# Feed-forward with taps read from PSUM, a ring of three down tiles, high parts made a round earlier and wide sums of squares

## Chip, cores and metric

The kernel runs on 8 cores of one Trainium2 chip. Every core works on its own 256 tokens of the 2048 and runs the same program; nothing is exchanged between cores. The metric is the device time of the slowest core in microseconds (us); the median of several runs is quoted.

## The reference, cut to what matters

One decoder layer: a mixer (convolution and attention) whose output goes through an output projection, and a gated feed-forward network. The change lies in what follows the mixer.

```python
x = x + mix @ w_o[l]                      # output projection
h = rmsnorm(x, g_ffn[l])                  # x * rsqrt(mean(x*x) + eps) * g
u = causal_dwconv(h @ w_up[l], w_ffn_conv[l])   # D_FF = 2816 columns twice, width 3
a, g = u[..., :D_FF], u[..., D_FF:]
x = x + (jax.nn.silu(g) * a) @ w_down[l]
return rmsnorm(x, g_final)
```

D_MODEL is 1024. Everything is float32.

## The kernel before

Activations lie transposed: channels on the 128 partitions, tokens along the free axis. A core holds Q = 258 tokens, its own 256 (OWN) and 2 before them for the convolution (HALO). The 1024 channels are C = 8 tiles.

**Split products.** A float32 operand is split into a high part (a copy in the format fp32r, made by ScalarE) and a low part (raw minus high, made by GpSimd for the weight slabs, by VectorE for everything else). One product is three matmuls: high by high, high by low, low by high (lines 84 to 86 in the helper `split_product`).

**Slabs.** A weight slab is 128 x 1024 elements (512 KB). `Slabs.load` has SyncE fetch it into one of RAW = 3 raw places, once the slab three before it has been split; `Slabs.high` (line 194) is ScalarE's copy and waits until the slab is loaded and until the matmuls on the slab that had its place four before are done (`mixed`, `raised`); `Slabs.low` (line 201) is GpSimd's subtraction, which raises `split`. There are PLACES = 4 places of high and low parts.

**mix_and_feed** is written as one program for each engine; every engine works in the order of the text, and semaphores join them.

- Output projection: 8 slabs, 192 matmuls. VectorE then forms `x1` (line 1696) in four pairs of channel tiles, ScalarE `h_hi` (line 1621), VectorE `h_lo` (line 1699). The norm's factor is not applied to h: it is applied to the result of the up-projection. ScalarE squares `x1`, VectorE adds the eight squares one after another (`add_square`, line 1691), and `sum_x1` sums over partitions with one float32 matmul with ones (line 1515). ScalarE's root and VectorE's reciprocal give `rstd_h`.
- Rounds f = 0 to 21. `up(f)` makes two tiles n = 2f and 2f+1 (the a half and the gate half), 24 matmuls each, in one of UP_BANKS = 4 PSUM banks. VectorE multiplies the tile by `rstd_h` into `z_sb` (line 1715); ScalarE makes the first of the three taps of the convolution (`u_sb`, line 1637); VectorE adds the other two (line 1723, four instructions for a pair of tiles). ScalarE applies silu to the gate half (line 1642), VectorE multiplies (`ff`, line 1729), ScalarE and VectorE split the product (`ff_hi` line 1646, `ff_lo` line 1732). The w_down tile of the round, 128 x 1024, is split by ScalarE and VectorE (`dn_hi` line 1597, `dn_lo` line 1735). `down(f)` is 24 matmuls that add up in banks 4 to 7.
- TensorE's order is up(0), up(1), up(2), down(0), up(3), down(1), ..., up(21), down(19), down(20), down(21) (DOWN_LAG = 2). `up_first` works through channel tiles 0 to 5 of both first tiles, then 6 and 7, then sum_x1.
- ScalarE's order in a round: two u_sb, two slab copies (for tiles 2f+4 and 2f+5), silu, ff_hi, dn_hi(f). VectorE's: two z, four taps, ff, ff_lo, dn_lo(f). GpSimd's: the low parts of the slabs. SyncE's: dn_raw(f), two slabs.
- The end: x2 = down result + x1 in 8 pieces (line 1739), their squares (line 1652), pair sums on GpSimd (line 1473), the sum over partitions on TensorE (line 1581), root, reciprocal, spread over partitions (line 1587), the last scaling (line 1748 on VectorE, line 1477 on GpSimd), and four stores of 256 KB from SyncE.

Of the kernel before, what the change touches and what calls it, by code (L numbers as in the profile page):

```python
# [1334 lines left out]
def mix_and_feed(nc, k, a, out, psum, slabs):  # L1335

    with ExitStack() as ctx:
        m = Memory(nc, ctx)
        dn_raw = m.sb("dn_raw", [P, 2, D])
        dn_hi = m.sb("dn_hi", [P, 2, D], F32R)  # L1340
        dn_lo = m.sb("dn_lo", [P, 2, D], F32R)
# [5 lines left out]
        x1_sq = m.sb("x1_sq", [P, Q])  # L1347
# [10 lines left out]
        z_sb = m.sb("z_sb", [P, 4, Q])  # L1358
# [13 lines left out]
        dn_loaded = m.sems("dn_loaded", 2)  # L1372
# [50 lines left out]
        LAST_PAIR = HEADS // 2 - 1  # L1423
        sum_ps = psum[:, 7, 0:Q]
# [9 lines left out]
        def _(sp):  # L1434
            def load_down(f):
                if f >= 2:
                    sp.wait_ge(dn_split, f - 1)
                sp.dma_start(dn_raw[:, f % 2, :], a["w_down"][f * P:(f + 1) * P, :]).then_inc(dn_loaded[f % 2], DMA)
# [12 lines left out]
            pieces = [(1, 2, 2), (1, 4, 2), (0, 0, OUT_ON_POOL), (1, 6, 2)]  # L1451
            for helper, c, n in pieces:
                sp.wait_ge(out_ready[helper], c + n - (OUT_ON_POOL if helper else 0))
                sp.dma_start(out[:, c:c + n, :], out_sb[:, c:c + n, :]).then_inc(out_stored, DMA)
            sp.wait_ge(out_stored, DMA * len(pieces))

        @block.gpsimd
        def _(pool):
# [11 lines left out]
            for c in range(0, C, 2):  # L1470

                pool.wait_ge(x2_squared, c + 2)
                g.tensor_tensor(sq[:, c, 0:OWN], sq[:, c, 0:OWN], sq[:, c + 1, 0:OWN], ALU.add).then_inc(x2_added, 1)
# [6 lines left out]
        def _(pe):  # L1480
# [47 lines left out]
            def up_first():  # L1528
# [9 lines left out]
                sum_x1()  # L1538

            def up(f):  # L1540
                for half in range(2):
                    n = 2 * f + half
                    pe.wait_ge(slabs.split, KV_SLABS + FIRST_UP + n + 1)
                    if n >= UP_BANKS:
                        pe.wait_ge(z_ready, n - UP_BANKS + 1)
                    else:
                        pe.wait_ge(x1_ready, n + 1)
                    up_tiles(n, range(C)).then_inc(raised, 1)

            def down(f):  # L1550
                pe.wait_ge(dn_split, f + 1)
                pe.wait_ge(ff_split, f + 1)
                if f == 0:
                    pe.wait_ge(rms_h_ready, 1)
                for c in range(C):
# [36 lines left out]
        def _(act):  # L1592
            def down_high(f):
                act.wait_ge(dn_loaded[f % 2], DMA * (f // 2 + 1))
                if f >= 2:
                    act.wait_ge(lowered, f - 1)
                nc.scalar.activation(dn_hi[:, f % 2, :], dn_raw[:, f % 2, :], ACT.Copy).then_inc(dn_hi_ready, 1)
# [20 lines left out]
            for pair in range(C // 2):  # L1618
# [6 lines left out]
                for c in (2 * pair, 2 * pair + 1):  # L1625
# [222 lines left out]
```

## Time and profile before

| | us |
|---|---|
| median of 3 runs | 631.53 (628.75 to 633.9) |
| profiled execution, its time | 630.61 |
| its span (core 4, the slowest; the others 620.0 to 627.0) | 628.9 |
| TensorE matmul busy in the span | 579.4 |
| VectorE busy | 430.6 |
| ScalarE busy | 307.2 |
| GpSimd busy | 281.2 |

The span is what one core shows between its first and last instruction; the time is 1.7 us longer. All rows below are of core 4. Busy shares say little here, since the stages have different limits: what counts is the order of events in the last 230 us. In the rows PE is TensorE (PEld its weight load), DVE is VectorE, ACT is ScalarE, POOL is GpSimd, SP is SyncE.

### The profile page before, as it was taken

What the parts mean: (1) busy time and instruction counts of PE and PEld (TensorE: products, weight loads), DVE (VectorE), ACT (ScalarE), POOL (GpSimd) and SP (SyncE); (2) the same over time, 40 slices, a digit from 0 to 9 for tenths busy, and PEclk for the clock granted to TensorE, in tenths of its full rate; (3) what the DMA queues carried; (4) which work ended last, traced back from release to release, by engine and by line L of the source; (5) the groups of instructions that cost most, each with busy time, mean ns of one, the idle gap of its engine ahead of it and who ended that gap; (6) DMA issues with size and microseconds to landing.
All of it is one profiled execution on the core that took longest, in us unless ns stands there. A gap on an engine that the chain in (4) does not pass through costs nothing. (4 is left out here: it accounts for less than half of the span.)

```text
span 628.9 us, 10975 instructions; the slowest of 8 cores (620.0 to 628.9 us)
## 1 busy us (share of the span) xinstructions
PE 579.4 (92%) x4244; PEld 547.5 (87%) x4244; DVE 430.6 (68%) x589; ACT 307.2 (49%) x501; POOL 281.2 (45%) x170
## 2 busy tenths in 40 slices
PE   7999999999999966989799999968999999999975
PEld 5789799899988966988798999968999999999965
DVE  2465766476537237788877975686788878887773
ACT  5636143143253322078856795635554454545542
POOL 4741020020046764257634563736555655566512
PEclk9999999999999977999989999989999999999996
DMA  8574441631636769969859952543555655566411
GB/s 224 163 220 169 167 168 68 195 150 58 235 96 180 211 173 207 216 170 208 198 123 213 276 116 75 182 186 125 177 174 169 195 179 183 160 183 190 146 35 67
DMA packets 50444, 104.23 MB, mean 166 GB/s; under 512 B 5404, under 2 KB 25532, under 8 KB 50236
## 3 DMA queue, kind: packets, MB, share of 16 engines
q1 hardware_dynamic: 50248, 103.52, 57.6%
q8 instruction: 34, 0.56, 0.4%
q14 instruction: 18, 0.15, 0.1%
q10 hardware_dynamic: 144, 0.00, 0.0%
HBM read 84.32 MB, written 19.19 MB: 165 GB/s over the span
## 5 line engine op out<-in xcount | busy, mean ns | idle before, releaser
L201 POOL TENSOR_TENSOR w_lo<-w_raw,w_hi 128x1024 fp32r<-128x1024 f32 (+1 forms) x72 | 179.8, 2514 | 160.2 <-ACT w_hi L194 149.9
L84 PE MATMUL psum<-h_hi,w_hi 128*128 128x258 f32 x352 | 102.8, 292 | 3.3 <-POOL w_lo L201 1.7
L85 PE MATMUL psum<-h_lo,w_hi 128*128 128x258 f32 x352 | 100.2, 285 | 0.0
L86 PE MATMUL psum<-h_hi,w_lo 128*128 128x258 f32 x352 | 99.8, 284 | 0.0
L194 ACT ACTIVATE w_hi<-w_raw 128x1024 fp32r<-128x1024 f32 (+1 forms) x72 | 73.3, 1049 | 39.6 <-PE psum L86 16.1
L1032 POOL TENSOR_TENSOR p_lo<-p_sb,p_hi 128x516 fp32r<-128x516 f32 x37 | 49.1, 1333 | 55.6 <-ACT p_hi L1173 55.2
L84 PEld LDWEIGHTS psum<-h_hi,w_hi 128*128 128x128 f32 x352 | 67.1, 191 | 7.2 <-POOL w_lo L201 5.0
L84 PE MATMUL psum<-w_hi,x_hi 128*128 128x260 f32 x256 | 73.2, 286 | 0.0
L86 PE MATMUL psum<-w_hi,x_lo 128*128 128x260 f32 x256 | 72.3, 283 | 0.0
L85 PE MATMUL psum<-w_lo,x_hi 128*128 128x260 f32 x256 | 72.1, 282 | 0.0
L85 PEld LDWEIGHTS psum<-h_lo,w_hi 128*128 128x128 f32 x352 | 67.4, 191 | 0.1
L86 PEld LDWEIGHTS psum<-h_hi,w_lo 128*128 128x128 f32 x352 | 67.3, 191 | 0.0
L476 POOL TENSOR_TENSOR k_lo<-k_f,k_hi 128x512 fp32r<-128x512 f32 (+1 forms) x20 | 24.8, 1240 | 87.3 <-ACT k_hi L591 87.3
L1167 ACT ACTIVATE p_sb<-psum 128x516 f32<-128x516 f32 x64 | 38.2, 598 | 33.6 <-PE psum L1085 29.7
L1559 PE MATMUL psum<-ff_hi,dn_hi 128*128 128x256 f32 x176 | 50.2, 285 | 4.6 <-DVE dn_lo L1735 4.6
L84 PE MATMUL psum<-x_hi,wk_hi 128*128 128x512 f32 x128 | 51.0, 399 | 3.4 <-DVE x_lo L662 3.4
L1253 DVE TENSOR_TENSOR run_max<-run_max,psum 128x516 f32<-128x516 f32 x56 | 38.6, 689 | 20.2 <-PE psum L1065 14.0
L1561 PE MATMUL psum<-ff_lo,dn_hi 128*128 128x256 f32 x176 | 50.1, 284 | 0.0
L1563 PE MATMUL psum<-ff_hi,dn_lo 128*128 128x256 f32 x176 | 49.9, 284 | 0.0
L85 PE MATMUL psum<-x_lo,wk_hi 128*128 128x512 f32 x128 | 49.9, 390 | 0.0
L86 PE MATMUL psum<-x_hi,wk_lo 128*128 128x512 f32 x128 | 49.8, 389 | 0.0
L1729 DVE TENSOR_TENSOR ff<-u_sb,s_sb 128x256 f32<-128x256 f32 x22 | 34.5, 1570 | 20.7 <-ACT s_sb L1642 20.7
(194 smaller groups left out, 1632.1 us busy)
## 6 DMA issues: line engine op xcount, KB each, us to landing
w_raw<-in_w_up SPq DMA_DIRECT2D x44, 512.0 KB, 4.5
dn_raw<-in_w_down SPq DMA_DIRECT2D x22, 512.0 KB, 4.4
v_d<-v_st SPq DMA_DIRECT2D x16, 512.0 KB, 2.8
w_raw<-in_w_own SPq DMA_DIRECT2D x16, 512.0 KB, 6.1
v_h<-v_d SPq DMA_DIRECT2D x8, 1024.0 KB, 9.9
x_raw<-in_x_chunks SPq DMA_DIRECT2D x15, 512.0 KB, 7.7
k_hi_d<-k_hi SPq DMA_DIRECT2D x16, 256.0 KB, 2.4
k_lo_d<-k_lo SPq DMA_DIRECT2D x16, 256.0 KB, 2.8
```

The lines of the kernel that those rows point to most:

```text
L84: nc.tensor.matmul(out, l_hi, r_hi, start=start and n == 0, stop=False)
L85: nc.tensor.matmul(out, l_hi, r_lo, start=False, stop=False)
L86: last = nc.tensor.matmul(out, l_lo, r_hi, start=False, stop=stop and n == len(parts) - 1)
L194: self.nc.scalar.activation(hi, raw, ACT.Copy).then_inc(self.hi_ready, 1)
L201: self.nc.gpsimd.tensor_tensor(lo, raw, hi.bitcast(F32), ALU.subtract).then_inc(self.split, 1)
L1032: g.tensor_tensor(p_lo[:, n % SPLIT_RING, :, :], p_sb[:, n % P_RING, :, :], p_hi[:, n % SPLIT_RING, :, :].bitcast(F32), ALU.subtract).then ...
L1167: nc.scalar.activation(p_sb[:, n % P_RING, :, :], score_ps(n), ACT.Exp).then_inc(exp_done, 1)
L1253: v.tensor_tensor(run_max[:, :, :], run_max[:, :, :], first_ps, ALU.max).then_inc(maxed, 1)
L1559: nc.tensor.matmul(to, dn_hi[:, f % 2, cols], ff_hi[:, f % 2, :], start=f == 0 and c % 2 == 0, stop=False, skip_group_check=True)
L1561: nc.tensor.matmul(to, dn_hi[:, f % 2, cols], ff_lo[:, f % 2, :], start=False, stop=False, skip_group_check=True)
L1563: end = nc.tensor.matmul(to, dn_lo[:, f % 2, cols], ff_hi[:, f % 2, :], start=False, stop=last, skip_group_check=True)
L1729: v.tensor_tensor(ff[:, f % 2, :], u_sb[:, 2 * f % 4, :], s_sb[:, f % 2, :], ALU.mult) \
```

## The change

- z stays in its PSUM bank: the multiplication by `rstd_h` writes back into the bank, and all three taps read it there. `z_sb` is gone. `up(f)` therefore waits, for its bank, until the taps of the tile four before are done (`convolved`), where it waited until z was copied out.
- dn_raw, dn_hi and dn_lo have three places instead of two. SyncE asks for down tiles 0 and 1 ahead of the first slabs of the rounds, then in each turn for two slabs and the down tile f+2.
- ScalarE's round has no slab copies between taps and silu: from round 1 on it is u_sb, u_sb, silu, ff_hi, dn_hi(f+1), and then the copies for tiles 2f+6 and 2f+7. The copies for tiles 4 and 5 come ahead of round 0, that for 6 between the taps and silu of round 0, that for 7 after dn_hi(0). VectorE makes dn_lo(f+1) where it made dn_lo(f), and both dn_lo(0) and dn_lo(1) in round 0.
- The squares of x1 are added in two wide instructions after all eight are there (1032 and 516 elements on each partition). Two matmuls with ones take the place of one, and they stand inside up(1), after the channel tiles 0 and 1 of tile 2.
- GpSimd makes the low part of slab 2 without a wait for VectorE (before: until all h_lo were done), and that of slab 3 after the wide sums.
- The end: x2 and its squares in pairs but for the last two tiles, whose squares go to TensorE without GpSimd's sum; the store of tiles 0 and 1 is issued by ScalarE instead of SyncE.

```diff
-        dn_raw = m.sb("dn_raw", [P, 2, D])          (dn_hi, dn_lo likewise)
+        dn_raw = m.sb("dn_raw", [P, DN_RING, D])    (DN_RING = 3)
+        LAST_GROUPS = [(c, 2) for c in range(0, C - 2, 2)] + [(C - 2, 1), (C - 1, 1)]
@@ SyncE
-                if f >= 2:
-                    sp.wait_ge(dn_split, f - 1)
+                if f >= DN_RING:
+                    sp.wait_ge(dn_split, f - DN_RING + 1)
...
+            for f in range(DN_RING - 1):
+                load_down(f)
             for f in range(F):
-                load_down(f)
                 for half in range(2):
                     slabs.load(sp, KV_SLABS + FIRST_UP + PLACES + 2 * f + half)
+                load_down(f + DN_RING - 1)
@@ GpSimd
             for n in range(PLACES):
-                pool.wait_ge(h_split, (2, 4, C, C)[n])
+                if n < 2:
+                    pool.wait_ge(h_split, 2 * n + 2)
+                elif n == PLACES - 1:
+                    pool.wait_ge(x1_added, 2)
                 slabs.low(pool, KV_SLABS + FIRST_UP + n)
@@ TensorE
             def sum_x1():
-                pe.wait_ge(x1_added, C - 1)
-                nc.tensor.matmul(h_sum_ps, ones[:, :], x1_sq[:, :], start=True, stop=True).then_inc(x1_summed, 1)
+                pe.wait_ge(x1_added, 2)
+                nc.tensor.matmul(h_sum_ps, ones[:, :], sq[:, 0, :], start=True, stop=False)
+                nc.tensor.matmul(h_sum_ps, ones[:, :], sq[:, 1, :], start=False, stop=True).then_inc(x1_summed, 1)
...
                     if n >= UP_BANKS:
-                        pe.wait_ge(z_ready, n - UP_BANKS + 1)
+                        pe.wait_ge(convolved, 4 * (f - UP_BANKS // 2) + 3 + half)
...
-                    up_tiles(n, range(C)).then_inc(raised, 1)
+                    up_tiles(n, range(2))
+                    if n == 2:
+                        sum_x1()
+                    up_tiles(n, range(2, C)).then_inc(raised, 1)
@@ ScalarE
             def down_high(f):
-                if f >= 2:
-                    act.wait_ge(lowered, f - 1)
+                if f >= DN_RING:
+                    act.wait_ge(lowered, f - DN_RING + 1)
...
+            for n in range(PLACES, PLACES + 2):
+                slabs.high(act, KV_SLABS + FIRST_UP + n)
             for f in range(F):
...
-                    nc.scalar.activation(u_sb[:, n % 4, :], z_sb[:, n % 4, HALO:Q], ACT.Copy,
+                    nc.scalar.activation(u_sb[:, n % 4, :], psum[:, n % UP_BANKS, HALO:Q], ACT.Copy,
...
-                for half in range(2):
-                    slabs.high(act, KV_SLABS + FIRST_UP + PLACES + 2 * f + half)
+                if f == 0:
+                    slabs.high(act, KV_SLABS + FIRST_UP + PLACES + 2)
...
-                down_high(f)
+                if f == 0:
+                    down_high(0)
+                    slabs.high(act, KV_SLABS + FIRST_UP + PLACES + 3)
+                if f + 1 < F:
+                    down_high(f + 1)
+                if f >= 1:
+                    for half in range(2):
+                        slabs.high(act, KV_SLABS + FIRST_UP + PLACES + 2 + 2 * f + half)
...
+            act.wait_ge(out_ready[0], OUT_ON_POOL)
+            act.dma_start(out[:, 0:OUT_ON_POOL, :], out_sb[:, 0:OUT_ON_POOL, :]).then_inc(out_stored, DMA)
@@ VectorE
-                for c in (2 * pair - 2, 2 * pair - 1):
-                    if c >= 1:
-                        add_square(c)
-            for c in (C - 2, C - 1):
-                add_square(c)
+            dve.wait_ge(x1_squared, C)
+            for n in (C // 2, C // 4):
+                v.tensor_tensor(sq[:, 0:n, :], sq[:, 0:n, :], sq[:, n:2 * n, :], ALU.add).then_inc(x1_added, 1)
+                if n == C // 2:
+                    dve.wait_ge(x1_added, 1)
...
-                    if n >= 4:
-                        dve.wait_ge(convolved, 4 * (f - 1))
-                    v.tensor_tensor(z_sb[:, n % 4, :], psum[:, n % UP_BANKS, 0:Q], rstd_h[:, :],
-                                    ALU.mult).then_inc(z_ready, 1)
+                    z = psum[:, n % UP_BANKS, 0:Q]
+                    v.tensor_tensor(z, z, rstd_h[:, :], ALU.mult).then_inc(z_ready, 1)
...
-                        v.scalar_tensor_tensor(u_sb[:, n % 4, :], z_sb[:, n % 4, HALO - back:HALO - back + OWN],
+                        v.scalar_tensor_tensor(u_sb[:, n % 4, :], psum[:, n % UP_BANKS, HALO - back:HALO - back + OWN],
...
+                for ahead in ((0, 1) if f == 0 else (f + 1,)):
+                    if ahead < F:
+                        down_low(ahead)
```

## Rows read from the trace of the kernel before

**Rows 1.** Busy time by window: engines, granted clock, DMA share, GB/s
```profile
610.00:620.00 10.00, 6.26 (x39) 5.96 (x37) 5.10 (x11) 5.93 (x13) 2.54 (x4) 0.83 0.01 2
```

**Rows 2.** Waits, 380 to 629 us: total us, times, longest
```profile
PE psum L1559 <- DVE dn_lo L1735: 4.6, 2, 3.1
PE psum L1515 <- DVE x_sq L1691: 4.3, 1, 4.3
```

**Rows 3.** Timeline, TensorE, round boundary: start us, us, instruction
```profile
484.35 0.28 PE L86 MATMUL psum<-h_hi,w_lo 128*128 128x258 f32 x1
...
487.57 0.28 PE L86 MATMUL psum<-h_hi,w_lo 128*128 128x258 f32 x1
...
490.41 0.28 PE L1563 MATMUL psum<-ff_hi,dn_lo 128*128 128x256 f32 x1
490.64 0.39 PE L84 MATMUL psum<-h_hi,w_hi 128*128 128x258 f32 x1
```

**Rows 4.** Timeline of ScalarE, VectorE and GpSimd, one round and the next z
```profile
486.10 0.91 ACT L1637 ACTIVATE u_sb<-z_sb,w_ffn_conv 128x256 f32<-128x256 f32 x2 [2.64 <-DVE z_sb L1715]
486.92 1.99 ACT L194 ACTIVATE w_hi<-w_raw 128x1024 fp32r<-128x1024 f32 x2
488.82 0.40 ACT L1642 ACTIVATE s_sb<-u_sb 128x256 f32<-128x256 f32 x1
490.90 0.42 ACT L1646 ACTIVATE ff_hi<-ff 128x256 fp32r<-128x256 f32 x1 [1.69 <-DVE ff L1729]
...
485.66 0.75 DVE L1715 TENSOR_TENSOR z_sb<-psum,rstd_h 128x258 f32<-128x258 f32 x2
489.25 1.62 DVE L1729 TENSOR_TENSOR ff<-u_sb,s_sb 128x256 f32<-128x256 f32 x1 [0.92 <-ACT s_sb L1642]
491.35 2.07 DVE L1732 TENSOR_TENSOR ff_lo<-ff,ff_hi 128x256 fp32r<-128x256 f32 x1 [0.48 <-ACT ff_hi L1646]
493.35 1.21 DVE L1735 TENSOR_TENSOR dn_lo<-dn_raw,dn_hi 128x1024 fp32r<-128x1024 f32 x1
494.49 0.74 DVE L1715 TENSOR_TENSOR z_sb<-psum,rstd_h 128x258 f32<-128x258 f32 x2
...
488.04 5.10 POOL L201 TENSOR_TENSOR w_lo<-w_raw,w_hi 128x1024 fp32r<-128x1024 f32 x2 [3.73 <-ACT w_hi L194]
```

**Rows 5.** Timeline of GpSimd and VectorE where x1 and h_lo begin
```profile
397.70 2.44 POOL L201 TENSOR_TENSOR w_lo<-w_raw,w_hi 128x1024 fp32r<-128x1024 f32 x1
398.62 0.76 DVE L1696 TENSOR_TENSOR x<-psum,x_own 128x258 f32<-128x258 f32 x2 [3.41 <-PE psum L86]
...
400.08 2.60 POOL L201 TENSOR_TENSOR w_lo<-w_raw,w_hi 128x1024 fp32r<-128x1024 f32 x1
400.35 2.62 DVE L1699 SCALAR_TENSOR_TENSOR h_lo<-x,g_ffn,h_hi 128x258 fp32r<-128x258 f32 x1
```

**Rows 6.** One line's instructions: count, ns min/median/max, first and last start
```profile
L1723 DVE SCALAR_TENSOR_TENSOR u_sb<-z_sb,w_ffn_conv,u_sb x88: 477/482/488, 423.5 to 609.1; 128x256 f32<-128x256 f32 x88
L1748 DVE SCALAR_TENSOR_TENSOR out_sb<-out_sb,g_final,psum x6: 473/473/479, 622.8 to 624.8; 128x256 f32<-128x256 f32 x6
```

**Rows 7.** Timeline, from the first slabs of up to the start of up(3)
```profile
407.25 2.52 POOL L201 TENSOR_TENSOR w_lo<-w_raw,w_hi 128x1024 fp32r<-128x1024 f32 x1 [0.76 <-DVE h_lo L1699]
...
419.05 1.07 PE L1515 MATMUL psum<-x_sq,ones 128*128 128x258 f32 x2 [4.30 <-DVE x_sq L1691]
...
425.76 1.28 ACT L1642 ACT_TABLE_LOAD   x1
...
437.62 0.39 PE L84 MATMUL psum<-h_hi,w_hi 128*128 128x258 f32 x1 [1.27 <-POOL w_lo L201]
```

**Rows 8.** DMA issues: count, KB each, median us to landing
```profile
w_raw<-in_w_up SPq DMA_DIRECT2D x44, 512.0 KB, 4.5
```

**Rows 9.** Timeline of the end, TensorE and GpSimd
```profile
617.73 0.84 PE L1581 MATMUL psum<-ones,sq 128*128 128x2 f32 x7
...
619.22 0.64 POOL L1473 TENSOR_TENSOR sq<-sq 128x256 f32<-128x256 f32 x1 [0.23 <-ACT sq L1652]
```

More of the change, by code:

```diff
@@ L1335, in mix_and_feed @@
 def mix_and_feed(nc, k, a, out, psum, slabs):
+    DN_RING = 3
     with ExitStack() as ctx:
         m = Memory(nc, ctx)
-        dn_raw = m.sb("dn_raw", [P, 2, D])
-        dn_hi = m.sb("dn_hi", [P, 2, D], F32R)
-        dn_lo = m.sb("dn_lo", [P, 2, D], F32R)
+        dn_raw = m.sb("dn_raw", [P, DN_RING, D])
+        dn_hi = m.sb("dn_hi", [P, DN_RING, D], F32R)
+        dn_lo = m.sb("dn_lo", [P, DN_RING, D], F32R)
         x_own = m.sb("x_own", [P, C, Q])
@@ L1446, in _ @@
                 slabs.load(sp, KV_SLABS + n)
+            for f in range(DN_RING - 1):
+                load_down(f)
             for f in range(F):
-                load_down(f)
                 for half in range(2):
                     slabs.load(sp, KV_SLABS + FIRST_UP + PLACES + 2 * f + half)
[L1451 to L1455, printed above, removed]
+                load_down(f + DN_RING - 1)
+            for c in range(OUT_ON_POOL, C, 2):
+                sp.wait_ge(out_ready[1], c + 2 - OUT_ON_POOL)
+                sp.dma_start(out[:, c:c + 2, :], out_sb[:, c:c + 2, :]).then_inc(out_stored, DMA)
+            sp.wait_ge(out_stored, DMA * (C // 2))
         @block.gpsimd
@@ L1469, in _ @@
                     slabs.low(pool, KV_SLABS + FIRST_UP + PLACES + 2 * f + half)
-            for c in range(0, C, 2):
-                pool.wait_ge(x2_squared, c + 2)
+            for c in range(0, C - 2, 2):
+                pool.wait_ge(x2_squared, c // 2 + 1)
                 g.tensor_tensor(sq[:, c, 0:OWN], sq[:, c, 0:OWN], sq[:, c + 1, 0:OWN], ALU.add).then_inc(x2_added, 1)
@@ L1557, in down @@
                     to, last = down_ps(c), f == F - 1
-                    nc.tensor.matmul(to, dn_hi[:, f % 2, cols], ff_hi[:, f % 2, :], start=f == 0 and c % 2 == 0,
+                    nc.tensor.matmul(to, dn_hi[:, dn, cols], ff_hi[:, f % 2, :], start=f == 0 and c % 2 == 0,
                                      stop=False, skip_group_check=True)
-                    nc.tensor.matmul(to, dn_hi[:, f % 2, cols], ff_lo[:, f % 2, :], start=False, stop=False,
+                    nc.tensor.matmul(to, dn_hi[:, dn, cols], ff_lo[:, f % 2, :], start=False, stop=False,
                                      skip_group_check=True)
-                    end = nc.tensor.matmul(to, dn_lo[:, f % 2, cols], ff_hi[:, f % 2, :], start=False, stop=last,
+                    end = nc.tensor.matmul(to, dn_lo[:, dn, cols], ff_hi[:, f % 2, :], start=False, stop=last,
                                            skip_group_check=True)
@@ L1576, in _ @@
                     down(f - DOWN_LAG)
-            for c in range(0, C, 2):
-                pe.wait_ge(x2_added, c // 2 + 1)
+            for c in (*range(0, C - 2, 2), C - 2, C - 1):
+                if c < C - 2:
+                    pe.wait_ge(x2_added, c // 2 + 1)
+                else:
+                    pe.wait_ge(x2_squared, C // 2 - 1 + c - (C - 3))
                 for t in range(OWN // P):
                     end = nc.tensor.matmul(o_sum_ps[:, t, :], sq[:, c, t * P:(t + 1) * P], ones[:, 0:2], start=c == 0,
-                                           stop=c == C - 2)
+                                           stop=c == C - 1)
             end.then_inc(x2_summed, 1)
@@ L1593, in down_high @@
             def down_high(f):
[L1594 to L1597 removed]
+                act.wait_ge(dn_loaded[f % DN_RING], DMA * (f // DN_RING + 1))
+                if f >= DN_RING:
+                    act.wait_ge(lowered, f - DN_RING + 1)
+                nc.scalar.activation(dn_hi[:, f % DN_RING, :], dn_raw[:, f % DN_RING, :],
+                                     ACT.Copy).then_inc(dn_hi_ready, 1)
             for to, half in (("num", 0), ("den", 1)):
@@ L1666, in _, with down_low @@
             v = nc.vector
+            def down_low(f):
+                dve.wait_ge(dn_hi_ready, f + 1)
+                v.tensor_tensor(dn_lo[:, f % DN_RING, :], dn_raw[:, f % DN_RING, :],
+                                dn_hi[:, f % DN_RING, :].bitcast(F32), ALU.subtract).then_inc(dn_split, 1)
             dve.wait_ge(sums_placed, 2)
@@ L1733, in _ @@
                                 ALU.subtract).then_inc(ff_split, 1)
-                dve.wait_ge(dn_hi_ready, f + 1)
-                v.tensor_tensor(dn_lo[:, f % 2, :], dn_raw[:, f % 2, :], dn_hi[:, f % 2, :].bitcast(F32),
-                                ALU.subtract).then_inc(dn_split, 1)
-            for c in range(C):
+                for ahead in ((0, 1) if f == 0 else (f + 1,)):
+                    if ahead < F:
+                        down_low(ahead)
+            for c, n in LAST_GROUPS:
                 dve.wait_ge(lowered, F + (c | 1))
-                v.tensor_tensor(out_sb[:, c, :], down_ps(c), x1[:, c, HALO:Q], ALU.add).then_inc(x2_ready, 1)
+                below = psum[:, 4 + c // 2, c % 2 * OWN:(c % 2 + n) * OWN].rearrange("p (c t) -> p c t", t=OWN)
+                v.tensor_tensor(out_sb[:, c:c + n, :], below, x1[:, c:c + n, HALO:Q], ALU.add).then_inc(x2_ready, 1)
             dve.wait_ge(rms_o_ready, 2)
```

23 lines of the change are left out of this document (9 added, 14 removed).

## The prediction

> **What bounds the kernel now.** I read the cores' spans first, then busy time by window, the waits of TensorE, and last the timelines of the engines side by side from 400 us on. Up to about 407 us the change touches nothing. After that TensorE has 44 up tiles and 22 down tiles, and the question is where it stands still.
>
> The pace of the matmuls: 27 of up between 484.35 and 487.57 us, 0.119 us each, and 24 of down between 487.57 and 490.41, 0.118 each [rows 3]. A round of 48 and 24 is 5.73 + 2.84 = 8.57 us of work. The round takes 8.83 us, from one z to the next (485.66 to 494.49) [rows 4]. At the boundary the first matmul of up(f) starts 0.23 after the one before it and itself takes 0.39 instead of 0.28 [rows 3]. GpSimd had begun two low parts at 488.04, 2.55 each, so the first ended at 490.59; TensorE went on at 490.64 [rows 3, 4]. So TensorE looks saturated but waits 0.26 us in each round for a slab that ends just in time. The reader is to see a loop that doesn't run through TensorE at all: GpSimd's second low part ends (493.14), ff_lo ends 0.3 later, dn_lo, z, ScalarE's u_sb, its slab copy, GpSimd's two low parts (5.10) and round again, 8.83 us [rows 4]. ff takes 1.62 and ff_lo 2.07 us for 256 elements, where the taps, as large, take 0.48 [rows 6]: both ended 0.3 us after a low part did. The same is seen where h_lo, with two inputs in SBUF, took 2.62 us and ended 0.3 after GpSimd (402.68), while x1, with an input in PSUM, took 0.38 apiece in the midst of a low part [rows 5]. VectorE with two SBUF inputs waits for GpSimd's instruction to end; with one in PSUM it doesn't.
>
> VectorE is almost a round behind TensorE for this reason, and that is paid at the end: down(20) and down(21) wait 1.5 and 3.1 us for dn_lo [rows 2], and after the second the clock falls: mean 0.83 over 10 us [rows 1], 3.4 us at the lower of the two levels (1.2 GHz), 1.7 us of work lost. At the start sum_x1 waits 4.3 us for the squares [rows 2].
>
> **The change, part by part.**
>
> *First stages.* GpSimd's low part of slab 1 runs from 407.25 to 409.77 [rows 7], and h_lo(4) ends then. Slab 2's low part now follows at once, to 412.2, so h_lo(5), free at 410.4 before, is caught until 412.5 (by the pattern of [rows 5], one VectorE instruction between two of GpSimd's). TensorE needs it after three matmuls: a new stall of 2.0 us. Then 21 + 12 matmuls of up_first to 416.5, two channel tiles of tile 2 to 417.2. The squares: x1(6) and x1(7) follow h_lo(5) to 413.2, h_hi takes ScalarE 0.9 more for both, sq 0.7, with a little overlap all eight are there at 414.4. Two wide sums of 1.2 and 0.65 (by dn_lo's 1.21 for 1024 [rows 4]; GpSimd is idle, as it waits for them) to 416.4, so sum_x1 finds them ready. It starts at 417.2 instead of 419.05 [rows 7], with a second matmul of 0.5: rstd_h and z come about 1.4 us earlier. The stall of 4.3 is gone from here, but most of it comes back below.
>
> *Round 0 and 1.* Slab 6 is asked for when slab 3 is split; that waits for the sums: 416.4 + 2.4 = 418.8, landing 4.5 later [rows 8] at 423.5. Its copy stands ahead of silu: 424.6; table load 1.28 [rows 7], silu 426.4; ff waits for GpSimd's low part of slab 6 (427.8), 428.1; ff_hi 428.5; dn_hi(0) 429.6; copy of slab 7 430.6; dn_hi(1) 431.7; dn_lo(1) is caught by slab 7's low part (433.2), ends 434.4. dn_lo(0) is done at 430.9: down(0), for which TensorE is free at 429.1, waits 1.8. up(3) now needs the taps of round 1 for its bank: z to 435.1, u_sb and taps to 436.6. TensorE was done with down(0) at 433.7 and waits 2.9 us. So up(3) starts at **436.6 instead of 437.62** [rows 7], a gain of 1.0. Bounds: if h_lo(5) slips through, the chain is 2 us earlier (gain 3); if slab 6 lands 2 us later than the median of 4.5, it is 1 us worse than before. I take 1.0, by the rows.
>
> *Steady rounds.* The loop is now: GpSimd's second low part ends, ff 0.3, ff_hi 0.48, dn_hi 1.04, slab copy 1.05 (half of 1.99), two low parts 5.10, with hand-overs 8.0 to 8.1 us [rows 4]. Taps and z lie beside GpSimd's 5.1 us: they have an input in PSUM. ff_lo and dn_lo lie in GpSimd's idle 3 us. 8.05 is under 8.57, so **TensorE sets the pace**; the slabs are ready half a round before use, and the taps of round f end 3 us before up(f+2) wants the bank. VectorE gains 0.5 us on TensorE each round until it stands at `raised`. From then on ScalarE, in order, holds the slab copies until up(f+1)'s halves are done, and u_sb behind them until 1.1 us after z; nobody who works for TensorE's next 5 us is behind that. SyncE: down tiles ahead of slabs wait on dn_split one round back, and a slab has over 5 us to land. So up(3) to down(21), 912 and 504 matmuls, take 912 x 0.119 + 504 x 0.118 = 168.4 us; before, 437.62 to 617.73 is 180.1 [rows 7, 9]. The 11.7 are 4.6 of waits for dn_lo, 1.7 of clock, 18 boundaries of 0.26 (4.7), and 0.7 of restarts. Should the boundaries keep their 0.26, 4.7 come back; that is a bound.
>
> Cost of a tap: 128x256 with a PSUM operand took 0.473, two SBUF operands 0.482 [rows 6]. z written back into PSUM is shown by no row; x1 from PSUM 0.38 [rows 5] is nearest, so 0 to 0.1 a piece; I take 0, and it would fit in the 0.5 us of slack anyway. The Trainium skill, "VectorE: DVE Perf Modes", section "Rules for kernel authors", would have a matmul's result copied to SBUF first if much is done with it, and its section on the TRN2 errata gives VectorE 62 cycles more from PSUM than from SBUF. By that, an estimate, four taps would cost 0.26 us more a round, a loop of 8.3, still under TensorE's round; the trace's 0.473 beside 0.482 doesn't agree.
>
> *Clock.* An idle stretch of 1.5 us (before down(20)) was not followed by a fall, one of 3.1 was [rows 1, 2]. The new waits of 2.0 and 2.9 lie between; 2.9 is nearer to 3.1, so I take one fall, 1.7 us on TensorE's path; bounds 0 and 3.4.
>
> *The end.* After the last down matmul 628.9 - 617.73 = 11.2 us are left [rows 9]. The last square skips GpSimd's 0.64 [rows 9], and one store is issued by another queue, some 0.3. Against it the pairs make VectorE start later. I take 0.6, bounds 0 and 1.2.
>
> **Sum:** 1.0 + 11.7 - 1.7 + 0.6 = 11.6 us less. Against the profiled 630.61: 619.0. The median of the runs is 0.9 above the profiled one: 631.53 - 11.6 = 619.9; I say **619.8**.
>
> **The rivals.**
>
> *A, the boundary stays.* The 0.26 could be TensorE's handling of a queue of waits, not the slab. Then 4.7 come back: 624.5. For it: every round has it. Against: 490.59 and 490.64, and down's two waits at 487.69 cost nothing [rows 3, 4]. Also here: two falls of the clock and a start no better than before. Chance 0.13.
>
> *B, a new loop as long as the old.* Copies held by `raised`, loads that land late, or dn_hi in front of the copies make the loop 8.8 again. VectorE stays behind, and the waits for dn_lo turn into waits for ff_lo at the end: 4.6 + 1.7 + 4.7 come back, 630. Chance 0.06.
>
> *C, slower.* GpSimd holds up VectorE's taps in PSUM too. Place: the taps now always fall into GpSimd's 5.1 us, where before they lay in its idle time. The first tap ends with the first low part, the others after the second: taps at 6.6 after GpSimd's start, silu, ff, ff_hi 7.9, dn_hi, copy: a loop of 10.1. From a loop of 9.2 on (8.57 plus 11.6 us over some 19 rounds) it is slower than before; at 10.1, 19 x 1.5 = 29 against a gain of 11.6: 649. Against: x1 in the midst of a low part [rows 5]. Chance 0.04.
>
> *D, less idle than I think.* h_lo(5) slips through or the clock doesn't fall: 616 to 618. Chance 0.15.
>
> **How the numbers follow.** Forecast 0.62 (617.5 to 622), A 0.13, B 0.06, C 0.04, D 0.15. Best case: start 3, no fall, end 1.2: 15.9 less, 615.6. The range reaches over A: **615 to 627**. A measurement tells 1% (6.3 us) from no change: faster than 625.2 holds the forecast, D and most of A, 0.88; within 1% the rest of A and B, 0.07; slower 0.05.
>
> **What the profile after would show.** (1) h_lo(5) of 2 us and a TensorE gap of 2.0 at 410.5. (2) sum_x1 without a wait, near 417. (3) up(3) waits for a tap, not for w_lo, near 436.6. (4) rounds of 8.57 at TensorE, no gap of 0.23 at up(f); taps 0.47 to 0.48 while GpSimd works. (5) no wait for dn_lo before down(20) and down(21). (6) last down matmul 10.5 us or a little less before the end. Wrong would make it: taps of over 1 us, TensorE waiting for taps or slabs in mid-run, a clock under 1.00 in more than one place.

## The result, and the profile after

| | before | changed | ratio |
|---|---|---|---|
| first measurement (4 runs each) | 631.11 us | 623.73 us | 0.9875 (0.9829 to 0.9921) |
| measured again (6 runs; 11 of before) | 630.88 us | 623.03 us | 0.9877 (0.9833 to 0.9921) |
| profiled execution | 630.61 us | 624.38 us | |

In some executions the cores of one die run longer at a lower clock; the ratios leave these executions out, so they aren't the quotients of two medians.

The change makes the kernel 1.2% faster, 7.4 to 7.9 us; forecast were 11.7 us (619.8), with 615 to 627 as the range. The direction holds, the size is two thirds of the forecast. The time lies in the range, but above the 617.5 to 622 of the forecast itself.

The two profiles can't be laid over each other directly. The slowest core was core 4 before and is core 0 now, and the work ahead of the change takes a different time on each core and in each execution: the first addition of x1 starts between 389.0 and 400.6 us. So I measure from that addition (`x<-psum,x_own`), and cut the rest into four stretches. Each number is the difference of two starts in the timeline of one core; the last stretch runs to the end of the span.

| stretch | before, core 4 | forecast | changed, core 0 |
|---|---|---|---|
| first x1 addition to sum_x1 | 20.4 | 18.6 | 20.8 |
| sum_x1 to the start of up(3) | 18.6 | 19.4 | 18.3 |
| up(3) to the last down matmul | 180.0 | 168.4 + 1.7 | 171.5 |
| last down matmul to the end | 11.3 | 10.7 | 11.5 |
| together; median of the 8 cores | 230.3; 229.8 | 218.8 | 222.1; 222.2 |

Over the cores the sum runs from 229.1 to 231.3 before and from 220.1 to 224.0 after. The whole gain lies in the third stretch.

First the steady rounds, the timeline of core 0 of the changed kernel, VectorE, ScalarE and GpSimd; it answers to [rows 4].

```profile
549.02 0.43 DVE L1739 TENSOR_TENSOR psum<-psum,rstd_h 128x258 f32<-128x258 f32 x1
551.00 0.43 DVE L1739 TENSOR_TENSOR psum<-psum,rstd_h 128x258 f32<-128x258 f32 x1 [1.56 <-PE psum L86]
552.52 1.66 DVE L1746 SCALAR_TENSOR_TENSOR u_sb<-psum,w_ffn_conv,u_sb 128x256 f32<-128x256 f32 x4 [1.08 <-ACT u_sb L1655]
554.66 0.42 DVE L1752 TENSOR_TENSOR ff<-u_sb,s_sb 128x256 f32<-128x256 f32 x1 [0.48 <-ACT s_sb L1660]
555.57 0.42 DVE L1755 TENSOR_TENSOR ff_lo<-ff,ff_hi 128x256 fp32r<-128x256 f32 x1 [0.48 <-ACT ff_hi L1664]
...
551.06 1.06 ACT L194 ACTIVATE w_hi<-w_raw 128x1024 fp32r<-128x1024 f32 x1 [1.82 <-PE psum L86]
...
549.31 2.44 POOL L201 TENSOR_TENSOR w_lo<-w_raw,w_hi 128x1024 fp32r<-128x1024 f32 x1 [3.36 <-ACT w_hi L194]
552.20 2.41 POOL L201 TENSOR_TENSOR w_lo<-w_raw,w_hi 128x1024 fp32r<-128x1024 f32 x1 [0.45 <-ACT w_hi L194]
```

The second z and the slab copy wait for TensorE (`<-PE psum L86`): VectorE has caught up and TensorE sets the pace. It caught up faster than forecast: from round 3 to round 6 the second z starts 4.1, 3.1, 2.0 and 0.9 us after its matmuls end, from round 7 on 0.04, so VectorE gained 1.1 us a round and not 0.5. The taps run through GpSimd's low part of 552.20 undisturbed, 1.66 us for four. ff and ff_lo take 0.42 each, where they took 1.62 and 2.07 [rows 4]: they now lie where GpSimd is idle.

The waits of TensorE on core 0 of the changed kernel (total us, times, longest), which answer to [rows 2]:

```profile
PE psum L84 <- DVE h_lo L1724: 2.9, 2, 1.9
PE psum L84 <- DVE u_sb L1746: 2.5, 1, 2.5
PE psum L1602 <- DVE rstd_o_diag L1768: 1.1, 1, 1.1
PE psum L1571 <- DVE dn_lo L1697: 0.9, 1, 0.9
```

The 4.3 us before sum_x1 and the 4.6 us for dn_lo at the end are gone. New are a second wait for h_lo, one of 0.9 for dn_lo before down(0), and one of 2.5 for a tap, that of up(3). The windows of core 0 show what they bring with them (the last three columns are the granted clock, the DMA share and GB/s); the third window is a steady one:

```profile
410.00:420.00 10.00, 7.11 (x36) 6.69 (x36) 7.55 (x8) 4.10 (x9) 5.74 (x3) 0.66 0.85 311
436.00:446.00 10.00, 7.53 (x51) 7.35 (x50) 7.95 (x16) 5.24 (x9) 3.04 (x3) 0.83 0.61 244
560.00:570.00 10.00, 10.00 (x85) 10.00 (x84) 4.79 (x11) 5.99 (x10) 5.67 (x4) 1.00 0.49 160
```

The clock falls to the lower level twice, at the second wait for h_lo and right behind the wait of up(3). The kernel before had a fall in its first stages too, behind the 4.3 us that sum_x1 waited for the squares; the prediction doesn't name it. Its core 4, around the start of sum_x1 at 419.05:

```profile
418.00:428.00 10.00, 8.54 (x54) 8.15 (x55) 5.59 (x10) 4.99 (x7) 3.30 (x3) 0.83 0.32 129
```

The first fall of the changed kernel in the timeline, of GpSimd, VectorE and TensorE, core 0:

```profile
408.86 4.92 POOL L201 TENSOR_TENSOR w_lo<-w_raw,w_hi 128x1024 fp32r<-128x1024 f32 x2 [0.76 <-DVE h_lo L1724]
409.69 4.37 DVE L1724 SCALAR_TENSOR_TENSOR h_lo<-x,g_ffn,h_hi 128x258 fp32r<-128x258 f32 x2 [0.25 <-ACT h_hi L1637]
...
414.11 0.58 PE L84 MATMUL psum<-h_hi,w_hi 128*128 128x258 f32 x1 [1.86 <-DVE h_lo L1724]
414.50 0.42 PE L85 MATMUL psum<-h_lo,w_hi 128*128 128x258 f32 x1
414.71 0.42 PE L86 MATMUL psum<-h_hi,w_lo 128*128 128x258 f32 x1
```

GpSimd's two low parts, those of slabs 1 and 2, run back to back (4.92), and VectorE's two h_lo take 4.37 instead of 2.02 before, to 414.06. TensorE waits for the second and then works at half pace: starts 0.21 apart instead of 0.12.

### The profile page after: what moved, and what is told of

Read it like the earlier page. It is cut to its first block and busy times, and to the rows that moved or that the text cites. A ratio compares the mean times of both kernels' runs of the same rounds, so it can differ in the third digit from the quotient of the medians.

```text
span 622.7 us, 10927 instructions; the slowest of 8 cores (611.0 to 622.7 us)
## 1 busy us (share of the span) xinstructions
PE 579.3 (93%) x4250; PEld 551.1 (89%) x4250; DVE 381.1 (61%) x581; ACT 307.9 (49%) x498; POOL 275.5 (44%) x169
## 5 line engine op out<-in xcount | busy, mean ns | idle before, releaser
L201 POOL TENSOR_TENSOR w_lo<-w_raw,w_hi 128x1024 fp32r<-128x1024 f32 (+1 forms) x72 | 174.2, 2429 | 153.6 <-ACT w_hi L194 142.5
L194 ACT ACTIVATE w_hi<-w_raw 128x1024 fp32r<-128x1024 f32 (+1 forms) x72 | 75.2, 1056 | 64.4 <-PE psum L86 41.7
L86 PE MATMUL psum<-h_hi,w_lo 128*128 128x258 f32 x352 | 101.4, 288 | 0.0
L84 PEld LDWEIGHTS psum<-h_hi,w_hi 128*128 128x128 f32 x352 | 68.6, 195 | 6.0 <-DVE h_lo L1724 3.3
L86 PE MATMUL psum<-w_hi,x_lo 128*128 128x260 f32 x256 | 72.4, 283 | 0.0
L85 PEld LDWEIGHTS psum<-h_lo,w_hi 128*128 128x128 f32 x352 | 69.0, 196 | 0.0
L86 PEld LDWEIGHTS psum<-h_hi,w_lo 128*128 128x128 f32 x352 | 68.6, 195 | 0.0
L86 PE MATMUL psum<-x_hi,wk_lo 128*128 128x512 f32 x128 | 50.9, 397 | 0.0
L84 PEld LDWEIGHTS psum<-w_hi,x_hi 128*128 128x128 f32 x256 | 48.2, 188 | 0.6 <-DVE logits L708 0.2
```

Of the source, the lines that this page charges most:

```text
L84: nc.tensor.matmul(out, l_hi, r_hi, start=start and n == 0, stop=False)
L85: nc.tensor.matmul(out, l_hi, r_lo, start=False, stop=False)
L86: last = nc.tensor.matmul(out, l_lo, r_hi, start=False, stop=stop and n == len(parts) - 1)
L194: self.nc.scalar.activation(hi, raw, ACT.Copy).then_inc(self.hi_ready, 1)
L201: self.nc.gpsimd.tensor_tensor(lo, raw, hi.bitcast(F32), ALU.subtract).then_inc(self.split, 1)
```

## The experiments

They are judged by the stretches above, in one profiled execution of each on all 8 cores. 1, 2, 4 and 5 ran together on one chip, 3, 6, 7 and the first part of 8 on another; the second part of 8 ran on a third chip, with the changed kernel and the version of 4 once more. The four stretches are those of the core named, which isn't always the slowest.

| kernel | x1 to sum_x1 | to up(3) | to last down | to the end | together: lowest, median, highest |
|---|---|---|---|---|---|
| before, core 4 | 20.4 | 18.6 | 180.0 | 11.3 | 229.1, 229.8, 231.3 |
| changed, core 0 | 20.8 | 18.3 | 171.5 | 11.5 | 220.1, 222.2, 224.0 |
| 1 taps from SBUF, core 5 | 21.3 | 18.6 | 189.0 | 11.8 | 238.6, 239.7, 241.0 |
| 2 copies in their old place, core 2 | 20.7 | 19.2 | 174.0 | 12.3 | 221.6, 224.0, 226.4 |
| 3 taps alone on the kernel before, core 0 | 20.1 | 18.3 | 175.3 | 11.4 | 224.4, 225.6, 226.8 |
| 4 start undone, core 4 | 20.4 | 18.5 | 169.4 | 12.5 | 219.5, 220.1, 222.3 |
| 5 slab 2 after six h_lo, core 1 | 16.8 | 18.4 | 171.5 | 11.5 | 217.6, 218.7, 221.5 |
| 6 round 0 in another order, core 0 | 20.0 | 14.6 | 169.9 | 11.4 | 213.2, 216.2, 218.0 |
| 7 both moves, core 4 | 17.3 | 14.7 | 169.9 | 11.4 | 210.7, 212.9, 213.3 |
| 8 end undone, core 0 | 20.1 | 18.4 | 171.5 | 11.3 | 216.7, 220.8, 222.7 |

**1. Taps from SBUF.**

```diff
-                    z = psum[:, n % UP_BANKS, 0:Q]
-                    v.tensor_tensor(z, z, rstd_h[:, :], ALU.mult).then_inc(z_ready, 1)
+                    v.tensor_tensor(z_sb[:, n % 4, :], psum[:, n % UP_BANKS, 0:Q], rstd_h[:, :],
+                                    ALU.mult).then_inc(z_ready, 1)
... (u_sb and the taps read z_sb; up(f) waits for z_ready again)
```

> The changed kernel with one part undone: z is copied to z_sb in SBUF again and all three taps read it there; the bank is free when z is copied. Measured from the first x1 addition to the end of the span, on each core, since the part before it differs by several us from run to run: before 229.1 to 231.3 us, changed kernel 220.1 to 224.0. My theory (a VectorE instruction with two SBUF inputs waits until GpSimd's instruction ends): the taps now fall into GpSimd's 5 us and are caught, the first until the first low part ends, the next until the second; the loop becomes about 9.9 us, TensorE waits in every round, 236 to 243 us. Rival (moving the slab copies made the gain, where z lies doesn't matter): rounds stay at 8.65, 220 to 224 us.

Measured: 238.6 to 241.0 us, as expected; 639.59 against 627.63 us of the kernel before in one run each: slower than before the change. The timeline of its core 5, VectorE and GpSimd:

```profile
500.20 4.78 DVE L1749 SCALAR_TENSOR_TENSOR u_sb<-z_sb,w_ffn_conv,u_sb 128x256 f32<-128x256 f32 x4 [0.41 <-ACT u_sb L1656]
505.46 0.43 DVE L1755 TENSOR_TENSOR ff<-u_sb,s_sb 128x256 f32<-128x256 f32 x1 [0.49 <-ACT s_sb L1661]
509.62 4.81 DVE L1749 SCALAR_TENSOR_TENSOR u_sb<-z_sb,w_ffn_conv,u_sb 128x256 f32<-128x256 f32 x4 [0.40 <-ACT u_sb L1656]
...
498.89 5.01 POOL L201 TENSOR_TENSOR w_lo<-w_raw,w_hi 128x1024 fp32r<-128x1024 f32 x2 [4.42 <-ACT w_hi L194]
508.32 5.04 POOL L201 TENSOR_TENSOR w_lo<-w_raw,w_hi 128x1024 fp32r<-128x1024 f32 x2 [4.42 <-ACT w_hi L194]
```

Four taps take 4.8 us instead of 1.66 and end about a microsecond after GpSimd's pair. The loop is 9.43 us (9.9 expected). This shows the mechanism, on the same order of the engines: what matters is where the tap's input lies. The Trainium skill, "SBUF — State Buffer", section "Who interferes with whom", says it as a rule: a VectorE instruction with two SBUF inputs contends with a GpSimd instruction that reads SBUF, for ports that only one of them can hold at a time; one with at most one SBUF input doesn't, outside the modes that use two ports. The 4.8 us here agree with the first half, the 1.66 us of the changed kernel with the second.

**2. Copies in their old place.**

```diff
-                if f == 0:
-                    slabs.high(act, KV_SLABS + FIRST_UP + PLACES + 2)
+                for half in range(2):
+                    slabs.high(act, KV_SLABS + FIRST_UP + PLACES + 2 * f + half)
... (no copies before round 0, after dn_hi(0) and at the end of a round)
```

> The changed kernel with one part undone: ScalarE's slab copies stand between taps and silu again, for tiles 2f+4 and 2f+5. Taps from PSUM and the ring of three down tiles stay. My theory (the loop GpSimd's second low part, ff_lo, dn_lo, z, u_sb, slab copy, two low parts): 8.83 us a round as before, the gap at the start of up(f) is back, VectorE is a round behind at the end and TensorE waits there for ff_lo; from the first x1 addition to the end 227 to 230 us. Rival (the gain came from the third down tile and its load ahead): rounds of 8.65, 220 to 224 us.

Measured: 221.6 to 226.4 us. My expectation missed: the rounds are 8.65, not 8.83. GpSimd's pairs and TensorE's wait at the end, on core 2:

```profile
500.34 4.96 POOL L201 TENSOR_TENSOR w_lo<-w_raw,w_hi 128x1024 fp32r<-128x1024 f32 x2 [3.66 <-ACT w_hi L194]
508.96 4.99 POOL L201 TENSOR_TENSOR w_lo<-w_raw,w_hi 128x1024 fp32r<-128x1024 f32 x2 [3.66 <-ACT w_hi L194]
...
PE psum L1571 <- DVE ff_lo L1749: 2.4, 1, 2.4
```

The pair takes 4.96 instead of 5.10 and ScalarE's two u_sb 0.84 instead of 0.91 [rows 4]: the old loop, still there, has become as short as TensorE's round by chance. But VectorE stays behind: one of the last down rounds waits 2.4 us for ff_lo on core 2, and on four of the eight cores the clock falls behind it. Moving the copies is worth 1.8 us of the median. That isn't the end alone: the median of the third stretch is 1.9 longer without the move (173.3 against 171.4), and up(3) starts 0.9 later after sum_x1, since the first copies moved too; the first stretch was 0.5 shorter here, and that lies within its spread between executions.

**3. Taps alone, on the kernel before.** The edit of experiment 1 the other way round, on the kernel before; nothing else is changed.

> The kernel before with one part of the change alone: z stays in PSUM and the three taps read it there; order of the engines, two down tiles, sums and end as before. My theory (from the run with the copies in their old place, where the loop was 8.64 instead of 8.83 us): the taps no longer hold up GpSimd's first low part and u_sb is 0.07 shorter, so the rounds are 8.64 and the gap at up(f) is gone, but VectorE stays a round behind and the waits at the end stay; from the first x1 addition to the end 225.5 to 227.5 us (before 229.1 to 231.3). Rival (the taps are worth nothing until the copies move): 229 to 231 us.

Measured: 224.4 to 226.8 us, median 225.6, as expected. GpSimd's pair takes 4.94, the next begins 8.60 after it, TensorE's rounds take 8.62 without a gap, and TensorE still waits 4.2 us for dn_lo at the end. GpSimd's timeline on core 0:

```profile
501.16 4.94 POOL L201 TENSOR_TENSOR w_lo<-w_raw,w_hi 128x1024 fp32r<-128x1024 f32 x2 [3.66 <-ACT w_hi L194]
509.76 2.42 POOL L201 TENSOR_TENSOR w_lo<-w_raw,w_hi 128x1024 fp32r<-128x1024 f32 x1 [3.66 <-ACT w_hi L194]
```

and TensorE's waits on that core:

```profile
PE psum L1514 <- DVE x_sq L1690: 4.3, 1, 4.3
PE psum L1558 <- DVE dn_lo L1732: 4.2, 2, 3.0
```

So the taps alone give 4.2 of the change's 7.6 us (medians 229.8, 225.6, 222.2). The shorter pair fits the taps no longer overlapping with GpSimd's first low part as a second user; I didn't test that by itself. Nor does any experiment show what the third down tile and its earlier load are worth alone: experiments 3 and 2 share the taps and the old place of the copies, and differ in the down tiles, the start and the end together (225.6 and 224.0).

**4. The start undone.**

```diff
-            dve.wait_ge(x1_squared, C)
-            for n in (C // 2, C // 4):
-                v.tensor_tensor(sq[:, 0:n, :], sq[:, 0:n, :], sq[:, n:2 * n, :], ALU.add).then_inc(x1_added, 1)
+            for c in (C - 2, C - 1):
+                add_square(c)
... (one matmul in sum_x1, at the end of up_first; GpSimd's slabs 2 and 3 after all h_lo)
```

> The changed kernel with its start undone: serial sums of squares, one matmul for sum_x1 at the end of up_first, GpSimd's low parts of slabs 2 and 3 after all h_lo. My theory (the wide sums' gain is given back by the caught h_lo(5) and the clock fall behind it): sum_x1 20.4 us after the first x1 addition, as before, with a TensorE wait of 4.3; from x1 to the end 220 to 223 us, no different from the changed kernel. Rival (wide sums are worth their 1 to 2 us even so): 224 to 226 us.

> The changed kernel with its start undone, timed. My theory from its single look (219.5 to 222.3 us from x1 to the end against 220.1 to 224.0): the new start as a whole costs the change up to 2 us, so this is 1 to 3 us faster than the changed kernel, 0.982 to 0.987 of the kernel before. Rival (the new start gains or is neutral): equal to the changed kernel or slower.

Measured: 219.5 to 222.3 us, a little under the 220 to 223 that I expected, and in a second execution 219.2 to 221.7, against 220.1 to 224.0 and 218.1 to 222.9 of the changed kernel. On one chip the median of 6 runs is 621.5 us, ratio 0.984 (0.9797 to 0.9883), for the changed kernel 623.03, 0.9877; that is as expected. The intervals overlap, so the times alone don't settle it; medians of the stretch (220.1, 220.2 against 222.2, 221.4) put the new start at 1 to 2 us of loss. The wait of 4.3 us for the squares is back and costs nothing more than what replaced it. A fall of the clock goes with it on every core, in the kernel before on seven of eight.

**5. Slab 2's low part after six h_lo.**

```diff
-                if n < 2:
+                if n < PLACES - 1:
                     pool.wait_ge(h_split, 2 * n + 2)
```

> The changed kernel with one wait added: GpSimd's low part of slab 2 waits until six h_lo are done, so that it cannot start in front of h_lo(5). My theory: no TensorE gap of 2.1 us before the channel tile 5, no fall of the clock there; sum_x1 about 17 us after the first x1 addition where the changed kernel shows 20.2 to 22.3; up(3) starts 1 to 3 us earlier and the stretch from x1 to the end is 218 to 220 us. Rival (the clock falls anyway, or slab 6's load sets the start of up(3)): sum_x1 comes earlier but up(3) and the end move by less than 1 us, 221 to 223 us.

Measured: 217.6 to 221.5 us, median 218.7. On seven of eight cores sum_x1 comes 16.3 to 17.3 us after x1 and the clock stays up there; core 0 has 19.7 and a fall, though it waits only once for h_lo, 1.7 us. The end moves by 3.5, more than the rival allows. With this wait the new start is better than the old one, 218.7 against 220.1 and 220.2 in experiment 4. TensorE's waits on core 1:

```profile
PE psum L84 <- DVE u_sb L1746: 2.5, 1, 2.5
PE psum L84 <- DVE h_lo L1724: 1.3, 1, 1.3
PE psum L1602 <- DVE rstd_o_diag L1768: 1.1, 1, 1.1
PE psum L1571 <- DVE dn_lo L1697: 0.8, 1, 0.8
```

One wait for h_lo is left, not two. The waits before down(0) and up(3) stay.

**6. Round 0 in another order.**

```diff
-                if f == 0:
-                    slabs.high(act, KV_SLABS + FIRST_UP + PLACES + 2)
...
                 if f == 0:
                     down_high(0)
-                    slabs.high(act, KV_SLABS + FIRST_UP + PLACES + 3)
                 if f + 1 < F:
                     down_high(f + 1)
-                if f >= 1:
-                    for half in range(2):
-                        slabs.high(act, KV_SLABS + FIRST_UP + PLACES + 2 + 2 * f + half)
+                for half in range(2):
+                    slabs.high(act, KV_SLABS + FIRST_UP + PLACES + 2 + 2 * f + half)
```

> The changed kernel with one move in round 0: ScalarE's copies of slabs 6 and 7 both come after dn_hi(1), instead of in front of silu and between dn_hi(0) and dn_hi(1). My theory (slab 6's load and low part hold up silu and ff, slab 7's low part catches dn_lo(1), and up(3) waits for the taps behind it): the waits of 1.1 and 2.5 us before down(0) and up(3) go or become under 0.5, the clock does not fall behind up(3); sum_x1 to up(3) 14.5 to 16 us instead of 18.3, from x1 to the end 217 to 219.5 us (changed kernel 220.1 to 224.0). Rival (up(3) then waits for slab 6 itself): sum_x1 to up(3) 17.5 to 19.

Measured: sum_x1 to up(3) 14.6 us on every core, instead of 18.3, no wait before down(0) or up(3), no fall behind up(3) on any core. Together 213.2 to 218.0 us, median 216.2, less than the 217 to 219.5 expected: the move gives 3.7 us ahead of up(3), and 1.5 besides where the clock fell there. The waits on core 0:

```profile
PE psum L84 <- DVE h_lo L1720: 3.0, 2, 1.9
PE psum L1602 <- DVE rstd_o_diag L1764: 1.1, 1, 1.1
```

**7. Both moves.**

> The changed kernel with both moves: GpSimd's low part of slab 2 after six h_lo, and the copies of slabs 6 and 7 after dn_hi(1). My theory: the two gains add: sum_x1 16.7 us after the first x1 addition, up(3) 15 us after that, no fall of the clock behind either, from x1 to the end 212.5 to 215 us; about 9 us under the changed kernel, 615 us, 0.973 to 0.978 of the kernel before. Rival (one stall hides the other): 216.5 to 219 us, 0.98 or more.

Measured: 210.7 to 213.3 us; 613.85 us median of 6 runs, ratio 0.9689 (0.9636 to 0.9741) to the kernel before. The stretch is where it was expected or lower, the ratio a little better than expected. The gains add, and this version beats both kernels. On core 4 ff_hi ends at 424.48 and VectorE's two dn_lo end at 427.83. GpSimd's pair for slabs 6 and 7 begins at 427.41, while the second dn_lo runs, and holds up neither; the two take 2.36 us:

```profile
424.06 0.42 ACT L1662 ACTIVATE ff_hi<-ff 128x256 fp32r<-128x256 f32 x1 [1.20 <-DVE ff L1748]
424.39 1.99 ACT L1612 ACTIVATE dn_hi<-dn_raw 128x1024 fp32r<-128x1024 f32 x2
426.29 1.99 ACT L194 ACTIVATE w_hi<-w_raw 128x1024 fp32r<-128x1024 f32 x2
...
425.47 2.36 DVE L1693 TENSOR_TENSOR dn_lo<-dn_raw,dn_hi 128x1024 fp32r<-128x1024 f32 x2 [0.53 <-ACT dn_hi L1612]
...
427.41 5.06 POOL L201 TENSOR_TENSOR w_lo<-w_raw,w_hi 128x1024 fp32r<-128x1024 f32 x2 [3.66 <-ACT w_hi L194]
```

**8. The end undone**, on the changed kernel and on the version with both moves: eight single tiles for x2 and squares, four pair sums on GpSimd, four stores from SyncE.

> The changed kernel with its end undone: x2, squares and pair sums by single tiles, all four pairs through GpSimd, four stores from SyncE. My theory (the fifth group of sums on TensorE and the three longer GpSimd sums take back what the two skipped steps give): from the last down matmul to the end 11.2 to 11.6 us, as in the changed kernel (11.4 to 12.1) and before (11.2 to 11.7). Rival (the new end gives its 0.6 and the store from ScalarE hides it): 11.9 to 12.3 us.

> The version with both moves, and with the end of the kernel before. My theory: the end is worth nothing either way: the last down matmul to the end 11.2 to 11.6 us, x1 to the end 212.5 to 213.5, the time within 1 us of the version with the new end (613.85). Rival (the new end is worth its 0.6 once TensorE doesn't stall): 0.5 to 1 us slower from the last down matmul to the end on every core.

Measured: 11.3 to 12.0 us from the last down matmul to the end, where the changed kernel has 11.4 to 12.1; 10.7 to 12.6 against 10.8 to 11.6 with both moves. The version with both moves and the old end took 614.57 us, 0.9742 (0.9707 to 0.9776), beside 613.85 on the other chip. The new end is worth nothing that can be seen. The last sums, GpSimd and TensorE of core 0 of the changed kernel, then TensorE of core 4 before:

```profile
610.80 2.08 POOL L1481 TENSOR_TENSOR sq<-sq 128x256 f32<-128x256 f32 x3 [21.59 <-ACT sq L1677]
...
611.49 2.96 PE L1596 MATMUL psum<-ones,sq 128*128 128x2 f32 x20
...
617.61 0.29 PE L1563 MATMUL psum<-ff_hi,dn_lo 128*128 128x256 f32 x1
...
619.91 0.61 PE L1581 MATMUL psum<-ones,sq 128*128 128x2 f32 x4 [0.25 <-POOL sq L1473]
```

The three pair sums end at 612.88, as late as ScalarE's last square (612.77), and TensorE then has three groups of four matmuls to do instead of one, to 614.45. The last down matmul starts at 611.20, so the sums are done 3.3 us after it; before they were done 2.9 after it (617.61 to 620.52). GpSimd's last sum ends earlier now (1.7 us after the last down matmul instead of 2.3), and the matmuls behind it take 1.6 us instead of 0.6.

**The changed kernel once more**, for the ratio in the first table:

> The changed kernel itself, once more, on one chip with the two others of this call. My theory: 0.985 to 0.992 of the kernel before; from the first x1 addition to the end 220 to 224 us on most cores.

Measured: ratio 0.9877, as expected; 218.1 to 222.9 us together, median 221.4, six of the eight cores in the expected 220 to 224.

## Why the prediction was right in direction and too large in size

**The loop outside TensorE: right.** VectorE with two SBUF inputs waits for GpSimd, with one in PSUM it doesn't; TensorE sets the pace afterwards, the gap at up(f) is gone, and the waits for dn_lo at the end with their clock fall as well. Experiment 1 shows the rule by its opposite. Rival C, GpSimd holding the PSUM taps too, is excluded; for taps from SBUF its direction came true, slower than before, with a loop of 9.43 where it had 10.1.

**Rival A: half of it came.** That the gap would stay is excluded: where the slab is ready in time, as here and in experiments 2 and 3, there is none. But A also held two falls of the clock and a start no better than before, and both happened. The measured 623.0 and 623.7 us lie nearer to its 624.5 than to 619.8. A clock under 1.00 in more than one place was one of the signs by which the prediction was to be called wrong, and six of the eight cores show it. That the time lies in 615 to 627 is owed to the range reaching over A, not to the sum.

**The credit: partly wrong.** I put the shorter round down to the new order of the slab copies. Experiments 2 and 3 show that PSUM taps alone bring the old loop to 8.60 to 8.65. The order gives the catching up, and with it the end.

**The term of the steady rounds: 1.6 us too large.** It was 168.4 us, and is 170.0 on cores without a fall. (With 0.119 and 0.118 as printed the prediction's sum gives 168.0; 168.4 comes with 0.1193 and 0.1183.) Two things are in it. First, 0.119 was read from 27 matmuls [rows 3]; over 15 rounds of the kernel before, the up matmuls away from the boundary run 0.120 apart, and so they do in every version. That makes 1.0: with the start undone (experiment 4) the stretch is 169.4. Second, the down matmuls run 0.118 apart there, in experiment 3 and before, but 0.120 in the changed kernel; that makes the other 0.6. So TensorE's round without a gap is 8.62 in experiments 3 and 4 and 8.65 in the changed kernel, and of the 0.26 that the prediction put on a gap the change gets 8.83 - 8.65 = 0.18.

**The first stages: the step that failed most.** I forecast the caught h_lo(5) and the gap of 2.0 (measured 2.14 between two starts), and then took one clock fall for the whole start, at up(3), "1.7 us on TensorE's path". Six of the eight cores show two, all eight the first. It comes at the new gap, which lies 0.35 us of work behind the wait of 1.0 for h_lo(4) (1.3 between starts), while I had weighed each idle stretch by itself. Over the 13 profiled executions the clock fell there on 42 of the 45 cores with both waits, and on 7 of the 57 with one (waits of over 0.3 us counted). That the second wait brings the fall is shown by this; why is open, as either wait alone (up to 1.9 us) was mostly not followed by one, and three cores with both had none. On core 0 26 matmuls run 0.21 apart instead of 0.12, 2.5 us. So sum_x1 comes 20.8 and not 18.6 after x1, and "a gain of 1.0" at up(3) became 39.1 instead of 39.0, none. Experiment 5 takes the catch away and gets 3.5 us back.

**Round 0: right in kind.** up(3) waits for a tap, 2.5 us (2.9 forecast, both from the chain slab 6, silu, ff, dn_lo(1)); down(0) 0.9 to 1.1 (1.8). Experiment 6 shows the chain by cutting it. The fall behind up(3) came on six of eight cores, and on five in the second execution: 171.3 to 171.5 us for the third stretch with it, 170.0 without, so 1.5 us (1.7 taken).

**The end: 0.6 forecast, nothing measured (11.5 against 11.3).** I counted GpSimd's sum that is skipped and not the two groups of matmuls that take its place.

What the prediction had too good, between the two slowest cores: 1.4 in the third stretch (1.6 for the pace, 0.2 back from the fall), 1.1 ahead of up(3), 0.8 at the end; of the 11.6 forecast 8.2 are left (230.3 to 222.1), 7.6 between medians. The time itself moved 7.4.

## What to carry to other kernels

When VectorE and GpSimd both work, list VectorE's instructions with two SBUF inputs and see in which of them GpSimd is active: either put an operand in PSUM, or make GpSimd start behind them. Work pulled ahead in an idle engine's queue isn't free: one low part a few microseconds early took 3.5 us from a gain of 11, one wait gave it back. And take an engine's pace over whole rounds, not from two dozen instructions: 0.001 us a matmul is 1 us in 900.

## What the runs showed of the hardware that was not expected

- Two idle stretches of TensorE, 1.3 and 2.1 us between starts with three matmuls between them, went with a fall to the lower level (window clock 0.66, 26 matmuls 0.21 apart) on core 0, and on 42 of 45 cores with two such waits. With one wait the clock mostly stayed at 1.00 (core 4 of experiment 7), but not always: core 0 of the version with both moves and the old end waited once, 1.8 us, and fell. The two cores in this order:

```profile
405.00:415.00 10.00, 8.27 (x66) 7.80 (x64) 8.95 (x11) 7.45 (x16) 7.15 (x3) 1.00 0.74 265
405.00:415.00 10.00, 8.25 (x54) 7.96 (x53) 7.47 (x10) 4.95 (x10) 6.60 (x3) 0.83 0.88 296
```

- ScalarE's 128x256 copy took 0.46 us from PSUM and 0.50 from SBUF; VectorE's z written back into PSUM 0.43, into SBUF 0.41; a tap 0.476 from PSUM, 0.482 from SBUF:

```profile
L1655 ACT ACTIVATE u_sb<-psum,w_ffn_conv x44: 451/460/476, 425.2 to 603.4; 128x256 f32<-128x256 f32 x44
L1739 DVE TENSOR_TENSOR psum<-psum,rstd_h x44: 420/428/435, 424.7 to 602.9; 128x258 f32<-128x258 f32 x44
L1746 DVE SCALAR_TENSOR_TENSOR u_sb<-psum,w_ffn_conv,u_sb x88: 473/476/485, 425.7 to 604.7; 128x256 f32<-128x256 f32 x88
```

- The down matmuls run 0.118 apart before, in experiment 3 and with the start undone, and 0.120 in the changed kernel, though TensorE waits in neither of the last two: 169.4 against 170.0 us for the third stretch on every core without a fall. Experiment 1, which has the new start and z_sb, shows 0.118 to 0.119 beside its gaps. The cause stays open; that the tiles lie elsewhere in SBUF would be one, not tested.
